# A decoder trunk's mixer: VectorE does the samples' outputs ahead of two units filled in the same step, and one fill quarter moves to the next step

## The diff under test

The room of the samples' state step goes from 6.2 to 5.2 and that of the value step from 4.3 to 5.3; with the quarters' places that moves one quarter, quarter 0 of c7, and with it the late taking of c6, from the state to the value step. At the head of the samples' out step VectorE takes only units that are due and not filled in that step; there are none, so that b0 and b1 are taken at the step's end, behind the outputs, the spreads and the scaling.

```diff
--- before.py
+++ after.py
@@ -446,7 +446,7 @@
         return 1.1 if tau < 2 else (2.8, 2.0, 1.2)[lev]
     if tau < 2:
         return {"tok": 7.0, "state": 3.0 + tau, "value": 2.2, "out": 7.5, "turn": 2.2}[kind]
-    return {"tok": 6.0, "state": 6.2, "value": 4.3, "out": 8.0, "update": 5.6, "turn": 0.5}[kind]
+    return {"tok": 6.0, "state": 5.2, "value": 5.3, "out": 8.0, "update": 5.6, "turn": 0.5}[kind]
 
 
 def spread_fills(units, cost):
@@ -1111,8 +1111,8 @@
         dve.wait_ge(edec_s, 1)
         link(nc.vector.tensor_tensor(bdec[:], beta[:], edec[:, :, 0, :], ALU.mult))
 
-        def take_late(n_step):
-            for what, m in late(n_step):
+        def take_late(units):
+            for what, m in units:
                 o = ps[:, (m + 1) % 2, 0:T]
                 if what == "c":
                     short_convolution(nc, dve, link, m, o, scw, short, unit_t, act_s, dve_s, phalo0, phalo, pre_s, ptail)
@@ -1125,8 +1125,8 @@
         for n_step, (tau, kind, lev) in enumerate(GDN_STEPS):
             t0, n = TILE[tau]
             causes = scausal if tau == 2 else causal
-            if (tau, kind) == (2, "out"):
-                take_late(n_step)
+            ready = [u for u in late(n_step) if (tau, kind) == (2, "out") and u not in fills[n_step]]
+            take_late(ready)
             if kind == "tok":
                 if tau:
                     dve.wait_ge(turn_t, 2 * tau)
@@ -1261,8 +1261,7 @@
                 at = slice(16 + 4 * m, 20 + 4 * m)
                 nc.vector.tensor_tensor(adaT[:, at, :], ps[:, 1, 0:4 * NSEQ].rearrange("p (c s) -> p c s", s=NSEQ),
                                         bada[:, at].unsqueeze(2).to_broadcast([P, 4, NSEQ]), ALU.add).then_inc(ada_s2, 1)
-            if (tau, kind) != (2, "out"):
-                take_late(n_step)
+            take_late([u for u in late(n_step) if u not in ready])
 
 
 def u_bank(tau):
```

## The program it belongs to

```
h = rms_norm(x, norm1_w) * (1 + sc1) + sh1
qkv, z, b_lin, a_lin, sc_b, sc_c, sc_h, gate_a, gate_b = split_cols(h @ w_in, IN_SIZES)

# branch A, by chunks (the prompt: 2 of 128 tokens; the samples: 8 sequences of 8 tokens)
u = uv - wk @ S                     # steps "state" and "value"
o = qd @ S + qkm @ u                # step "out"
S = S * cd + kt.T @ u               # step "update" for the samples
o = o * rsqrt(mean(o * o) + eps) * gdn_norm_w * silu(z)
y_a = o @ w_branch_a

# branch B
pre = sc_c * sc_h
y_b = (sc_b * causal_dwconv(pre_ext, sc_conv_w)) @ w_branch_b

merged = sigmoid(gate_a) * y_a + sigmoid(gate_b) * y_b
x = x + g1 * (merged @ w_out)
# then the router and the experts
```

## The kernel as it stood

| | us |
|---|---|
| median of 3 runs (lowest, highest) | 1691.54 (1690.79, 1693.17) |
| profiled execution, its span | 1693.79, 1692.0 |
| TensorE busy, whole span | 1524.2 (90%) |
| VectorE busy, whole span | 750.6 (44%) |
| 413.6 to 423.0 (state step): TensorE busy, VectorE busy, granted clock | 5.02, 8.99, 1.00 |
| right sides ready for the value matmuls (VectorE L1216 ends) | 418.07, 420.80 |
| convolution of c5 ends, of c6, of c7 (VectorE L1330) | 423.03, 425.25, 436.97 |
| value matmuls (L916 x16) at 425.51 | 3.67 |
| outputs' matmuls (L925 x16) at 435.63 | 1.96 |
| VectorE outputs, first L1224 to last L1246 | 445.76 to 453.08 |
| first update (L943 x8) at 450.93, second at 462.50 | 3.78, 1.99 |
| fills behind them (L776 x24) at 454.64, at 464.42 | 7.93, 6.73 |

### Profiler output for the unedited kernel

The page is one execution under the profiler, slowest core; times in us unless marked ns, Lnnn a source line. Parts: engine busy times, 40 slices in busy tenths (PEclk is TensorE's granted clock), DMA queues, the critical chain, the costliest instruction groups (busy, mean ns, idle before and its releaser), DMA issues.

```text
span 1692.0 us, 27361 instructions
## 1 busy us (share of the span) xinstructions
PE 1524.2 (90%) x10131; PEld 878.8 (52%) x10132; DVE 750.6 (44%) x1515; ACT 377.6 (22%) x765; POOL 181.4 (11%) x288
## 2 busy tenths in 40 slices
PE   5999999998899999678899999999999899888996
PEld 3676786964566776445544444334343434334344
DVE  2466343346430011645624536345363554535446
ACT  2354122120412000222311212112121221212113
POOL 2011211301004100144800000000000000000000
PEclk8999999999799999789999999999999999999998
DMA  9419216231185342199998999999999999999994
GB/s 337 157 65 283 100 50 219 81 112 50 50 262 208 114 176 108 54 397 404 422 422 329 422 374 422 422 422 422 390 423 422 422 421 422 422 422 422 422 422 200
DMA packets 115090, 494.69 MB, mean 292 GB/s; under 512 B 9947, under 2 KB 27548, under 8 KB 65831
## 3 DMA queue, kind: packets, MB, share of 16 engines
q1 hardware_dynamic: 113426, 493.64, 73.7%
q10 hardware_dynamic: 1608, 0.28, 0.1%
HBM read 487.45 MB, written 6.43 MB: 292 GB/s over the span
## 4 chain that ended last, share of the span: by engine, by line
PE 39%; DMA 7%; DVE 6%; issue 3%; POOL 2%; ACT 2%; DVEq 1%; ACTq 0%; SPq 0%
PE ps_moe L2118 26%; PE ps_moe L2095 5%; DMA ext<-in_w_gate 5%; PE ps_moe L1701 2%; DMA ring<-in_w_down 2%; DVE hid L2349 2%; PE ps_moe L2178 2%; POOL xs L1863 1%; PE ps_moe L2138 1%; POOL matrix L1874 1%; DVE yrow_b L2317 1%; PE ps_moe L2064 1%; DVE hid L2352 1%; PE ps_moe L2134 1%; PE ps_moe L2169 1%
## 5 line engine op out<-in xcount | busy, mean ns | idle before, releaser
L776 PE MATMUL ps_mix<-hT,ring 128*128 128x320 f32 x896 | 263.3, 446 | 9.7 <-DVE ring L1330 5.6
L776 PEld LDWEIGHTS ps_mix<-hT,ring 128*128 128x128 f32 x896 | 170.3, 195 | 89.3 <-issue 20.3
L2118 PE MATMUL ps_moe<-ring,hT_moe 128*64 128x512 f32 x672 | 151.9, 610 | 3.1 <-ACT hT_moe L2034 3.1
L2118 PE MATMUL ps_moe<-ext,xg 128*64 128x512 f32 x672 | 148.5, 599 | 4.2 <-issue 3.1
L2118 PE MATMUL ps_moe<-ring,xg 128*64 128x512 f32 x672 | 147.1, 594 | 0.0
L2349 DVE TENSOR_SCALAR hid<-ps_moe 128x256 f32<-128x256 f32 (+1 forms) x96 | 48.7, 507 | 149.9 <-PE ps_moe L2064 110.9
L2118 PEld LDWEIGHTS ps_moe<-ring,hT_moe 128*64 128x64 f32 x672 | 54.3, 141 | 93.1 <-issue 92.7
L2118 PEld LDWEIGHTS ps_moe<-ext,xg 128*64 128x64 f32 x672 | 48.1, 138 | 94.8 <-issue 92.9
L2326 DVE TENSOR_TENSOR work<-work,ps_moe 128x640 f32<-128x640 f32 x124 | 96.0, 814 | 1.0
L2095 PE MATMUL ps_moe<-ring,hT_moe 128*32 128x256 f32 x1216 | 76.9, 398 | 21.6 <-DMA ring<-in_w_down 12.4
L2118 PEld LDWEIGHTS ps_moe<-ring,xg 128*64 128x64 f32 x672 | 47.0, 137 | 91.1 <-issue 91.1
(11 more groups left out here) (424 smaller groups left out, 2172.6 us busy)
## 6 DMA issues: line engine op xcount, KB each, us to landing
ext<-in_w_gate SPq DMA_DIRECT2D x128, 1024.0 KB, 15.0
ring<-in_w_up SPq DMA_DIRECT2D x128, 1024.0 KB, 15.6
ring<-in_w_down SPq DMA_DIRECT2D x128, 1024.0 KB, 14.8
ring<-in_w_in SPq DMA_DIRECT2D x18, 2048.0 KB, 7.9
ring<-in_w_ada SPq DMA_DIRECT2D x12, 2048.0 KB, 8.5
ext<-in_state_gdn_rec SPq DMA_DIRECT2D x8, 512.0 KB, 7.4
out_rec_sample<-ext SPq DMA_DIRECT2D x8, 512.0 KB, 6.0
ring<-in_w_branch_b SPq DMA_DIRECT2D x2, 2048.0 KB, 8.2
```

Source lines behind the costliest of these rows:

```text
L776: last = nc.tensor.matmul(out, ring[:, place(i), k, P * j:P * j + P], rhs[:, k, :], start=k == 0, stop=k == NC - 1)
L2118: ends = [nc.tensor.matmul(ps[MID * a:MID * a + MID, bank + blk, :], lhs(blk, c), w[:, k, HALF * a:HALF * a + HALF], start=c == 0 and not ...
```

## Timing with the edit

Run time went down by 0.73%.

The changed kernel took 1678.81 us (median of 4 runs, 1678.36 to 1682.52), the kernel before 1691.88 us (4 runs, 1690.79 to 1693.17). The ratio is 0.9927, 95% interval 0.9904 to 0.9949: 13.1 us less, and inside the range forecast. The interval spans 8.6 to 16.2 us, so the kernel's time alone cannot confirm the forecast to a microsecond.

What follows compares the result with a forecast made beforehand. TensorE sets the time where the change acts. First update 10.7 us sooner, taking 2.0 instead of 3.8 us, its fills 6.7 instead of 7.9: 13.7 us in all; likeliest 1678.5 us, range 1673.5 to 1685.5.

Steps and rivals of the forecast that it cites:

- the first wait would leave 1.1 and 1.3 us: Value matmuls run while VectorE convolves c5; 1.1 and 1.3 us of waiting left in place of 4.5 and 0.9.
- The 0.9 us that it set beside the old wait of 4.5: Around the value matmuls: counted as waiting in the kernel before, beside the 4.5 us before c7's quarter 0.
- VectorE's 7.3 us of outputs would fit beside the fills of b0 and b1: Out step: outputs end near 437.2 beside 7.8 us of fills; b0 taken at 437.7, b2 wants its bank at 438.5.
- The way to a slower kernel that it named: Outputs outlast the fills, b2 waits, clock halves, late takes delay spreads: near 1696 us; slower by over 0.2%: 0.02.
- the first update would start 10.7 us sooner within the stage: Samples' first update on TensorE: starts near 440.2 instead of 450.9, 10.7 us sooner.
- its fills 6.7 instead of 7.9: Fills of the first update on TensorE: 6.7 instead of 7.9 us, beside an update of 2.0 instead of 3.8.
- the lead would reach the end: Routing and the experts' loads are released by TensorE's later units, so the 13.7 us lead should reach the kernel's end.
- The five fill quarters ahead of the outputs' matmuls: From c7's quarter 0 on, TensorE at full clock: the five quarters end near 428.6, not 435.7.
- its risk, at 5 us: Shorter waits may still halve TensorE's clock for one stretch, which gives about 5 us back.
- the 13.7 us of the sum: First update 10.7 us sooner, taking 2.0 instead of 3.8 us, its fills 6.7 instead of 7.9: 13.7 us in all.
- the likeliest time, 1678.5 us: Whole kernel: likeliest 1678.5 us, range 1673.5 to 1685.5; faster by over 0.2%: 0.95.

Runs made afterwards that it cites:

- the one with an unchanged stage: The kernel before with 16 unread matmuls put into TensorE's stream in each of the two 4.5 us waits: 1695.60 us against 1692.92 us, ratio 1.0014.

## Looking back

### Why the prediction was right

**The main cause.** TensorE, which sets the time in the mixer, waited twice for VectorE, 4.5 us each: once before the first quarter of unit c7, whose PSUM bank VectorE emptied late, and once before the samples' first update, because VectorE prepared its input only after it had taken units b0 and b1. After each wait TensorE ran at a granted clock of 0.50 (1.2 GHz), once for 10 us and once for 6. The change put the value matmuls into the first wait and took the second away, and with them went most of the half-clock time. (c7's quarter itself starts no sooner, 11.98 us behind the stage's start against 11.97; what shrank is what came behind it.) From the samples' last state matmuls to the turn (the stage) the kernel before takes 76.03 us and the changed one 63.09, 12.94 us less; the kernel's median fell by 13.1 us, from 1691.88 to 1678.81.

**What each half is worth.** With only the fill quarter moved behind the value matmuls the stage was 4.28 us shorter and the kernel took 1689.03 instead of 1692.92 us. With only VectorE's order changed (outputs ahead of b0 and b1) the stage was 7.61 us shorter and the kernel took 1685.45 us. They add up to all but 1 us of the whole.

**How much of it is the clock.** With the waits of the kernel before filled by matmuls that nobody reads, so that the work behind them was held up just as long but TensorE kept working, the stage took 68.16 us: 7.87 us of it had been the half clock, and the kernel fell from 1693.05 to 1685.66 us. The waits themselves went from 4.46 + 4.53 to 1.24 + 1.14 us, 6.61 less. The changed kernel keeps 3.3 us at 0.50; with its two short waits filled in the same way its stage was 1.63 us shorter. The sum, 7.87 + 6.61 − 1.63 = 12.85, accounts for the 12.94 us measured. The Trainium skill says in "TensorE: Matmul & The Clock Gate" (Part 1, What's actually happening) that the slow clock is the array's default and activity releases it. By that, the trace agrees: the same instructions ran at 1.00 as soon as the wait was filled with work.

**Step by step.** The order of events that the prediction gave is the one in the trace; two of its sizes were off and are told behind this list.

- It said that the first wait would leave 1.1 and 1.3 us; they are 1.24 and 1.14. (The 0.9 us that it set beside the old wait of 4.5 was idle time of the weight loads; the value matmuls did not wait there, and the figure enters no sum.)
- It said that VectorE's 7.3 us of outputs would fit beside the fills of b0 and b1, with b0 taken 0.8 us before its bank is wanted. They took 7.32 us, and b0 was taken 0.7 us before b1 was filled, so b2, the unit that takes over b0's bank, never waited. The way to a slower kernel that it named, outputs outlasting the fills, did not come about.
- It said that the first update would start 10.7 us sooner within the stage; it was 9.95 (39.82 us behind the stage's start before, 29.87 after). That it would take 2.0 instead of 3.8 us, and its fills 6.7 instead of 7.9, came out as 1.99 and 6.73.
- It said that the lead would reach the end, since the routing and the experts' loads follow TensorE's units. In the six kernels whose stage was shorter (by 4.28, 7.61, 7.87, 12.56, 12.94 and 14.57 us) the median fell by 3.9, 7.5, 7.4, 13.8, 13.1 and 14.0 us, each against the kernel before measured with it; in the one with an unchanged stage it rose by 2.7 us, with an interval that includes no change. That the lead reaches the end is shown by this; the reason given for it was not tested by itself.

**The terms that were off.** Two were, and half of the larger was cancelled by the other. The five fill quarters ahead of the outputs' matmuls (the four of c7 and b0's first) were priced at full clock, to end 7.1 us sooner. They started at half clock and ended 5.3 us sooner (the outputs' matmuls began 24.52 us behind the stage's start before, 19.18 after). The prediction had named a half clock behind the shorter waits as its risk, at 5 us, and left it out of the sum; the stretch was 3.3 us long and cost 1.6 us. The other way, it had the first update come 10.7 us sooner, only 3.6 us more than the five quarters; measured, the second wait gave 4.61 us (from the outputs' matmuls to the first update 15.30 us before, 10.69 after). At full clock the stage won not the 13.7 us of the sum but 14.57, as the changed kernel with its short waits filled shows, and the half clock took 1.63 of it back. That the likeliest time, 1678.5 us, lies 0.3 us from the 1678.81 measured is therefore in part luck.

**Not explained by the change.** The two profiled executions are 15.1 us apart in span. The changed one had reached the stage 1.7 us earlier, lost 2.7 us between the turn and the routing (205.40 against 202.74 us) and took 3.1 us less from there to the end (999.04 against 1002.12 us). In the profiles of the six other kernels, with the same code in both parts, the first took 200.7 to 204.0 us and the last 1004.6 to 1009.1 us. Both parts thus vary by some us between executions; what causes it stays open.

### What to carry to other kernels

Price a wait of the engine that sets the time with the slow clock behind it: here two waits of 4.5 us cost 9.0 us of standing and 7.9 us of slow matmuls. When a helper engine takes results late, let it first do the work that the busy engine will need next, and put units that are still being filled behind it, as long as the work fits beside the fill. Where a fill needs a PSUM bank that the helper has not emptied yet, put it behind matmuls that need less of the helper's work: here the value matmuls needed results that were ready at 418.1 and 420.8 us, the fill a bank that came free only at 423.0.

### What the runs showed that was not expected

Behind two waits of only 1.24 and 1.14 us, with 1.08 us of matmuls between them, came 3.3 us at a granted clock of 0.50; with 1.34 us of unread matmuls in each, that stretch was gone.

The half clock lasted although TensorE was working again: of the 10 us behind the kernel before's first wait it was busy for 9.92, of the 6.1 us behind the second for 6.07.

How long the half clock lasts behind the same wait is not fixed. Behind the wait before the first update, the fills took 7.93 us in the kernel before and 8.92 us in the kernel with only the quarter moved, against 6.73 us at full clock. Nor does the clock fall at the same place around a later wait of 3.2 us, which both the kernel before and the changed one have. The transposes ahead of it took 2.80 us before and 4.29 us after, and those behind it 1.03 and 1.87 us. In the kernel before the granted clock was 1.00 up to this wait (528 to 534 us) and 0.66 in the 5 us behind it; in the changed kernel it was 0.69 from 513 to 523 us and 0.80 in the next 10.

```profile
513.72 4.29 PE L1465 MATMUL ps_br<-ident,tails 128*27 128x128 f32 x24 [0.53 <-ACT work L1428]
521.18 1.87 PE L1470 MATMUL ps_br<-ident,ptails 128*18 128x128 f32 x8 [3.17 <-ACT trow L1431]
```

These two rows are from the timeline of the kernel after.

Single executions lie apart: the eight profiled ones, with the same instructions up to there, reached the last 16 state matmuls between 406.82 and 411.54 us, and the kernel before ranged from 1683.2 to 1699.9 us over 28 runs. How much of that is such differences of the clock is not shown. A gain of 1.6 us that a trace shows plainly cannot be read from such times.
